# Hybrid S5 / short-conv block on eight cores: row-group scan inputs, token-major gates and output projections, split output weights, transposed merge, gate in quarters

## What was changed

- `scan_inputs`: the block-diagonal 128-row B matrix (zeroed, then filled by eight DMAs) is replaced by a dense one. Each matmul takes 32 rows of it, and the four matmuls of a real or imaginary part go to the row groups 0, 32, 64, 96 and to four different banks.
- rc and rs: natural layout, still plain float32, with the hidden rows stationary and 512 weight columns streaming.
- co and so: natural layout with split float32r operands. So 12 more weight units are split, and the activations `cv` and `y2` too.
- The merge is then token-major, and is transposed on TensorE (eight 128x128 transposes) before wo.
- gc units no longer stand between `powers` and `earlier`; one stands ahead of them, the others behind.
- The second half of gate is computed and finished in two quarters of 256 columns; the inverse root has one operation less.
- PSUM banks are given out by one table, and the ring of split tail weights has 7 slots instead of 6.

```diff
-    units += channels("gc", KD) + channels("gs", KS) + channels("rc", KD) + channels("rs", KD) + channels("bc", KD)
+    units += channels("gc", KD) + channels("gs", KS)
+    for name in ("rc", "rs"):
+        units += natural(name, 0, D) + natural(name, 1, D)
+    units += channels("bc", KD)
...
+        units += natural("co", half, D) + natural("so", half, SSM_W)
...
+TAIL = ("co", "so", "wo", "ple", "gate")
+SPLIT = ("x", "wu") + TAIL
 HALVED = (("x", 0), ("x", 1))
-NATURAL = ("wo", "ple", "gate")
+NATURAL = ("rc", "rs") + TAIL
...
+    RAW, RING, TAIL_RING = 14, 4, 7
...
+    BANKS = [(("u", b), (b,)) for b in range(7)] + [(("own_norm", 0), (7,)), (("u", 7), (0,)), (("gc", 0), (1,))]
+    BANKS += [(("u_t", 0), (4,))] + [((name, b), ((5, 6, 7, 4)[b % 4],)) for name in ("e_t", "v") for b in range(G // 4)]
+    BANKS += [(("gc", 1), (2,)), (("gs", 0), (3,)), (("bu", 0), (4, 5, 6, 7)), (("rc", 0), (0,)), (("rc", 1), (1,))]
+    BANKS += [(("rs", 0), (2,)), (("y", 0), (3,)), (("bu", 1), (4, 5, 6, 7)), (("rs", 1), (0,)), (("bc", 0), (1,))]
+    BANKS += [(("bc", 1), (2,)), (("xc", 0), (0,)), (("cc", 0), (4,)), (("xc", 1), (5,)), (("cc", 1), (6,))]
+    BANKS += [(("xc", 2), (7,)), (("cc", 2), (0,)), (("xc", 3), (1,)), (("cc", 3), (2,)), (("glu", 0), (3,))]
+    BANKS += [(("co", 0), (4,)), (("so", 0), (5,)), (("co", 1), (6,)), (("m_t", 0), (3,)), (("so", 1), (7,))]
+    BANKS += [(("wo", 0), (0,)), (("wo", 1), (1,)), (("m_t", 1), (4,)), (("ple", 0), (2,)), (("ple", 1), (3,))]
+    BANKS += [(("x1_t", 0), (5,)), (("x1_t", 1), (6,)), (("gate", 0), (7,)), (("gate", 1), (4,)), (("gate", 2), (0,))]
+    bank_of = dict(BANKS)
+    before_on_bank, last_on_bank = {}, {}
+    for job, used in BANKS:
+        before_on_bank[job] = list(dict.fromkeys(last_on_bank[b] for b in used if b in last_on_bank))
+        last_on_bank.update((b, job) for b in used)
...
+    PARTS = [slice(0, HALF), slice(HALF, HALF + HALF // 2), slice(HALF + HALF // 2, D)]
...
-        b_big = at("b_big", 160, [P, 2, PAIRS, P])
-        xt_hi = at("xt_hi", 168, [P, KD, NT], f32r)
+        b_c = at("b_c", 160, [P, 2, KS, P])
+        xt_hi = at("xt_hi", 180.5, [P, KD, NT], f32r)
...
+        cv_hi = at("cv_hi", 172, [P, KD, NT], f32r)
+        cv_lo = at("cv_lo", 196.5, [P, KD, NT], f32r)
+        y2_hi = at("y2_hi", 142, [P, KS, NT], f32r)
+        y2_lo = at("y2_lo", 126, [P, KS, NT], f32r)
...
+        def rotated_inputs(c, ri):
+            first = (2 * (c % 2) + ri) * NT
+            return banks[:, 4:8, first:first + NT]
+        def y_cols(c):
+            return slice(c * NT, (c + 1) * NT)
...
             def merged_hi(half):
-                act.wait_ge(merged_ready, half + 1)
-                S.activation(flat(m_hi[:, half_tiles(half)]), flat(sig_rc[:, half_tiles(half)]),
-                             ACT.Copy).then_inc(m_hi_done, 1)
+                job = ("m_t", half)
+                wait_side(act, job)
+                S.activation(flat(m_hi[:, half_tiles(half)]), ps(job), ACT.Copy).then_inc(m_hi_done, 1)
+            def conv_hi(pair):
+                k = slice(2 * pair, 2 * pair + 2)
+                act.wait_ge(z_ready, pair + 1)
+                S.activation(flat(cv_hi[:, k]), flat(cv[:, k]), ACT.Copy).then_inc(cv_hi_done, 1)
...
+            xc_copy(0)
+            xc_copy(1)
+            hi_tail("co", 0, 0)
+            conv_hi(0)
+            xc_copy(2)
+            hi_tail("co", 0, 2)
+            conv_hi(1)
+            xc_copy(3)
+            hi_tail("so", 0, 0)
+            conv_hi(2)
+            hi_tail("so", 0, 1)
+            conv_hi(3)
...
+            hi_tail("co", 1, 0)
+            act.wait_ge(y2_done, 1)
+            S.activation(flat(y2_hi[:]), flat(y2[:]), ACT.Copy).then_inc(y2_hi_done, 1)
             act.wait_ge(pt_loaded, 16)
             S.activation(flat(pt_hi[:]), flat(pt_raw[:]), ACT.Copy).then_inc(pt_hi_done, 1)
+            hi_tail("wo", 0, 0)
+            merged_hi(0)
             hi_tail("wo", 1, 1)
-            merged_hi(0)
-            hi_tail("wo", 1, 2)
             merged_hi(1)
             hi_tail("gate", 0, 1)
...
+            for part, cols in enumerate(PARTS):
+                if part == 0:
+                    wait_main(act, ("gate", 0))
+                else:
+                    act.wait_ge(gate_done, part)
+                S.activation(sig_e[:, cols], gate_ps(part), ACT.Sigmoid).then_inc(sig_e_ready, 1)
+                act.wait_ge(e_ready, part + 1)
                 S.activation(junk[:, cols], e_val[:, cols], ACT.Square,
-                             accum_out=ssq_e[:, half:half + 1]).then_inc(esq_done, 1)
+                             accum_out=ssq_e[:, part:part + 1]).then_inc(esq_done, 1)
...
-                yield V.tensor_single_scalar(b.bitcast(i32), a.bitcast(i32), 1, ALU.arith_shift_right)
-                ts(a, a, -0.5, ALU.mult)
-                yield ts(o.bitcast(i32), b.bitcast(i32), -1.0, ALU.mult, 1597463007.0, ALU.add)
+                ts(o.bitcast(i32), a.bitcast(i32), -0.5, ALU.mult, 1597463007.0, ALU.add)
+                yield ts(a, a, -0.5, ALU.mult)
...
+            conv(0)
+            lo_tail("co", 0, 0)
+            conv(1)
+            conv_lo(0)
+            lo_tail("co", 0, 2)
+            conv(2)
+            conv_lo(1)
+            lo_tail("so", 0, 0)
+            conv(3)
+            conv_lo(2)
+            lo_tail("so", 0, 1)
+            conv_lo(3)
             dve.wait_ge(glu_sig, 1)
-            V.tensor_tensor(y2[:], glu_gate[:], sgs[:], ALU.mult).then_inc(y2_ready, 1)
+            V.tensor_tensor(y2[:], glu_gate[:], sgs[:], ALU.mult).then_inc(y2_done, 1)
...
+            lo_tail("co", 1, 0)
+            dve.wait_ge(y2_hi_done, 1)
+            V.tensor_tensor(y2_lo[:], y2[:], y2_hi[:].bitcast(f32), ALU.subtract).then_inc(y2_ready, 1)
...
+            lo_tail("co", 1, 2)
             merge_conv(0)
+            lo_tail("co", 1, 3)
+            merge_ssm(0)
+            lo_tail("so", 1, 1)
+            merged_lo(0)
+            lo_tail("wo", 0, 0)
+            merge_conv(1)
             lo_tail("wo", 1, 0)
-            merge_ssm(0)
+            merge_ssm(1)
             lo_tail("wo", 0, 1)
-            merged_lo(0)
-            lo_tail("wo", 1, 1)
-            merge_conv(1)
-            lo_tail("wo", 0, 2)
-            merge_ssm(1)
-            lo_tail("wo", 1, 2)
             merged_lo(1)
             lo_tail("gate", 0, 1)
...
+            def native_rows(name, between):
+                for half in range(2):
+                    o = opened((name, half))
+                    for kk in range(KD // 2):
+                        u = (name, half, kk)
+                        wait_raw(pe, u)
+                        for j in range(2):
+                            k = 2 * kk + j
+                            last = M.matmul(o, own(k), slot(u)[:, half_cols(j)], start=(k == 0), stop=(k == KD - 1))
+                        last.then_inc(unit_used, 1)
+                        if (half, kk) in between:
+                            between[half, kk]()
...
-                for ri, name in enumerate(("bu_r", "bu_i")):
-                    o = open_side((name, c))
+                for ri in range(2):
+                    o = rotated_inputs(c, ri)
                     for i in range(4):
-                        last = M.matmul(o[:, i * NT:(i + 1) * NT], b_big[:, ri, 4 * c + i, :], u_f[:, c, :],
-                                        start=True, stop=True)
-                    last.then_inc(side_done, 1)
+                        rows_i = slice(32 * i, 32 * i + 32)
+                        last = M.matmul(o[:, i, :], b_c[rows_i, ri, c, :], u_f[rows_i, c, :], start=True, stop=True)
+                last.then_inc(side_done, 1)
...
             transposes(("u_t", 0), lambda i: u_own[:, i * P:(i + 1) * P])
+            channel_units("gc", 4, 5)
             pe.wait_ge(pw_ready, 1)
-            for b in range(4):
+            for b in range(8):
                 powers(b)
-            channel_units("gc", 4, 5)
-            for b in range(4, 8):
-                powers(b)
-            channel_units("gc", 5, 6)
             pe.wait_ge(u_ready, NPRIOR + 1)
-            for b in range(4):
+            for b in range(8):
                 earlier(b)
-            channel_units("gc", 6, 7)
-            for b in range(4, 8):
-                earlier(b)
-            channel_units("gc", 7, 8)
+            channel_units("gc", 5, 8)
...
+            def first_outputs():
+                opened(("y", 0))
+                outputs(0)
+                opened(("bu", 1))
+                scan_inputs(2)
+                scan_inputs(3)
+            native_rows("rc", {})
+            native_rows("rs", {(0, 0): first_outputs, (1, 0): lambda: outputs(1)})
+            channel_units("bc", 0, KD, {2: lambda: outputs(2)})
...
+            def merged_transposes(half):
+                pe.wait_ge(merged_ready, half + 1)
+                transposes(("m_t", half), lambda i: sig_rc[:, 4 * half + i, :])
```

(156 more changed lines are left out.)

89 lines of the change are left out of this document (36 added, 53 removed).

## What the kernel has to compute

```python
h    = rms_norm(x, pre_norm)
u_ssm, g_ssm, xc, bc, cc, g_conv, r_ssm, r_conv = split(h @ w_in)     # 1024 -> 512,512,1024 x6
y    = s5_ssm(u_ssm, ...)            # 32 groups x 16 channels, 64 complex states each
y    = gelu(y); y = y * sigmoid(y @ w_glu + b_glu) * silu(g_ssm)
y_a  = y @ w_ssm_out                                                  # 512 -> 1024
z    = bc * causal_dwconv(cc * xc, conv_w) * silu(g_conv)
y_b  = z @ w_conv_out                                                 # 1024 -> 1024
o    = (sigmoid(r_ssm) * y_a + sigmoid(r_conv) * y_b) @ w_o           # 1024 -> 1024
x    = x + rms_norm(o, post_norm)
e    = (p @ w_ple) * sigmoid(x @ w_ple_gate)                          # 256 -> 1024, 1024 -> 1024
out  = x + rms_norm(e, ple_norm)
```

## The kernel as it stood

| | value |
|---|---|
| median of 3 runs | 239.51 us (237.77 to 240.03) |
| profiled execution, its own time | 237.86 us |
| its span on the slowest core (core 2) | 236.0 us |
| cores' spans | 233.3 to 236.0 us |
| TensorE (PE) busy | 219.9 us, 93% |
| VectorE (DVE) busy | 172.9 us, 73% |
| ScalarE (ACT) busy | 73.3 us, 31% |
| DMA | 58.65 MB, 248 GB/s over the span |
| chain that ended last | PE 53%, DVE 26%, issue 2%, ACT 1% |
| granted clock, mean of core 2 | 0.975 |

### One profiled run, no edit

One profiled execution on the slowest core, in us unless ns is written; L12 is line 12 of the kernel. 1 busy time (PEld: TensorE's weight loads), 2 busy tenths in 40 slices (PEclk: granted clock), 3 DMA queues, 4 the chain that ended last, 5 costly groups with the idle time before them and its releaser, 6 DMA issues.

```text
span 236.0 us, 4255 instructions; the slowest of 8 cores (233.3 to 236.0 us)
## 1 busy us (share of the span) xinstructions
PE 219.9 (93%) x1702; PEld 203.6 (86%) x1702; DVE 172.9 (73%) x430; ACT 73.3 (31%) x114; POOL 5.3 (2%) x9
## 2 busy tenths in 40 slices
PE   8499999999989999999899999999999999997950
PEld 8378888888979999999899999999999999886840
DVE  0498999999891099999999996164441565989744
ACT  2476447310675413011010100010002460875520
POOL 1000000010005000000000000000000000000000
PEclk9769999999999999999999999999999999999995
DMA  5997696799999698489578697999999999940002
GB/s 97 278 342 269 189 284 249 230 322 294 314 337 366 155 320 289 144 278 287 163 231 284 220 296 248 276 271 328 335 348 328 340 343 284 329 183 0 0 0 89
DMA packets 17875, 58.65 MB, mean 248 GB/s; under 512 B 2112, under 2 KB 3264, under 8 KB 17856
## 3 DMA queue, kind: packets, MB, share of 16 engines
q1 hardware_dynamic: 17712, 58.34, 77.3%
q10 hardware_dynamic: 144, 0.05, 0.2%
HBM read 57.86 MB, written 0.52 MB: 247 GB/s over the span
## 4 chain that ended last, share of the span: by engine, by line
PE 53%; DVE 26%; issue 2%; ACT 1%; DVEq 0%; ACTq 0%
PE banks L1201 37%; DVE tree L629 4%; PE banks L1173 3%; PE banks L1175 3%; PE banks L1174 3%; PE banks L1268 3%; PE banks L1252 2%; DVE rot L629 2%; PE banks L1277 1%; DVE rot L963 1%; DVE ring_lo L629 1%; DVE turn_r L789 1%; DVE turn_i L792 1%; DVE dbl_a L787 1%; DVE dbl_a L790 1%
## 5 line engine op out<-in xcount | busy, mean ns | idle before, releaser
L1201 PE MATMUL banks<-hx,raw 128*128 128x128 f32 (+1 forms) x832 | 95.0, 275 | 0.0
L1201 PEld LDWEIGHTS banks<-hx,raw 128*128 128x128 f32 x832 | 93.8, 191 | 0.8 <-issue 0.4
L457 ACT ACTIVATE ring_hi<-raw 128x1024 fp32r<-128x1024 f32 (+1 forms) x28 | 27.4, 994 | 22.8 <-DMA raw<-in_x_blocks 10.7
L629 DVE TENSOR_TENSOR ring_lo<-raw,ring_hi 128x1024 fp32r<-128x1024 f32 (+1 forms) x28 | 31.7, 1145 | 3.1 <-ACT ring_hi L457 2.5
L1173 PE MATMUL banks<-wu_hi,ring_hi 128*128 128x512 f32 x64 | 26.3, 411 | 3.5 <-DVE wu_lo L635 2.9
L1174 PE MATMUL banks<-wu_lo,ring_hi 128*128 128x512 f32 x64 | 25.9, 404 | 0.0
L1175 PE MATMUL banks<-wu_hi,ring_lo 128*128 128x512 f32 x64 | 25.8, 404 | 0.0
L1173 PEld LDWEIGHTS banks<-wu_hi,ring_hi 128*128 128x128 f32 x64 | 12.6, 197 | 7.0 <-issue 3.1
L1175 PEld LDWEIGHTS banks<-wu_hi,ring_lo 128*128 128x128 f32 x64 | 12.6, 197 | 2.7
L1174 PEld LDWEIGHTS banks<-wu_lo,ring_hi 128*128 128x128 f32 x64 | 12.6, 197 | 2.6
L1201 PE MATMUL banks<-cv,raw 128*128 128x128 f32 x128 | 14.6, 275 | 0.0
(11 more groups left out here) (160 smaller groups left out, 289.5 us busy)
## 6 DMA issues: line engine op xcount, KB each, us to landing
raw<-in_w_units SPq DMA_DIRECT2D x88, 512.0 KB, 7.9
rows_x<-in_x_rows SPq DMA_DIRECT2D x8, 512.0 KB, 7.1
raw<-in_x_blocks SPq DMA_DIRECT2D x6, 512.0 KB, 11.8
raw<-in_x_blocks SPq DMA_DIRECT2D x4, 256.0 KB, 9.7
hx<-in_x_ext SPq DMA_DIRECT2D x1, 520.0 KB, 9.3
b_big<-in_b_blk SPq DMA_DIRECT2D x8, 64.0 KB, 3.4
post_row<-in_post_norm SPq DMA_DIRECT2D x1, 512.0 KB, 7.6
ple_row<-in_ple_norm SPq DMA_DIRECT2D x1, 512.0 KB, 10.2
```

Source lines behind the costliest of these rows:

```text
L457: S.activation(hi[:, cols], slot(u)[:, cols], ACT.Copy).then_inc(hi_done, 1)
L629: return V.tensor_tensor(o, a, b, op)
L1201: last = M.matmul(o[:, cols], w[:, at_k:at_k + P], moving(k), start=(k == 0), stop=(k == k_count - 1))
```

## On the chip

New time over old: 0.9695, so faster.

| | before | changed |
|---|---|---|
| median of 4 runs | 238.92 us | 231.61 us (230.51 to 232.73) |
| ratio | | 0.9695, 95% interval 0.9624 to 0.9765 |
| span of the profiled execution, slowest core | 236.0 us | 228.7 us |
| median span of the 8 cores | 234.6 us | 228.1 us |

The kernel is 3.1% faster.

A forecast was written before the change was run, and what follows sets the result against it. From about 113 us to the end of gate TensorE's list of work was taken to set the end, unless VectorE fails to supply it. Savings of 11 us, less costs given back, net -7.7 from 239.5: 232.0 us, range 227.5 to 236.5.

The forecast's parts named there:

- Rates read from the trace: TensorE: plain 128-column matmul 0.223 us, split group of three 0.69 us; co saves 3.4 us, so 1.7, eight transposes add 1.
- Row groups overlap about threefold, as column groups do: Scan inputs: if row groups overlap as the outputs' column groups do, the inputs fall from 7.9 to about 2.8 us.
- All 5 us of it reach the end, since TensorE hardly waits from 113 us on: Scan inputs: the 5 us saved counts in full, because TensorE's work list sets the end.
- Powers and earlier without filler cost 0.5 us of waits for ScalarE: At powers and earlier: without filler, TensorE waits for ScalarE's evictions, costing 0.5 us.
- rc and rs token-major save 0.5 us: At rc and rs: fewer, longer matmuls stream the same columns; 28.6 us become 27.5 to 29, saving 0.5.
- VectorE's queue gives back 1.2 us at the fourth wo unit and 1.5 before the residual: Around wo: VectorE's queue is nearly as long as TensorE's work, so stalls of 1.2 and 1.5 us.
- The quarter at the end and two operations less give 1.3 us: End of gate: halving sigmoid, product and square behind the last matmul saves 0.9 us; two operations fewer save 0.4.

## Looking back

### Why the prediction was right, and which steps missed

The forecast was 232.0 us; the kernel took 231.6 against 238.9 before (ratio 0.9695). What made it faster is a shorter list of work on TensorE (219.9 to 209.7 us busy), together with an earlier start of VectorE's chain of states, without which most of the gain would have been lost in a wait and in the slower clock behind it. With the gc units put back between `powers` and `earlier` (the matmuls that prepare that chain), and all else as changed, the time from the first gc matmul to the end was 177.5 us, against 171.0 in the changed kernel and 178.2 before.

- **Rates read from the trace: held.** A plain 128-column matmul was put at 0.223 us, a group of three split 512-column ones at 0.69 us, and co with so at 5.1 us less (its own 14.3 and 11 us for co, and half of that for so, give 4.9), plus transposes. The stage went from 21.4 to 17.0 us with one of the two groups of transposes (0.44 us) in it, so by 4.8 without it. With co and so unsplit it took 20.6 us.
- **Row groups overlap about threefold, as column groups do: held.** The estimate was 7.9 to 2.8 us. Scan inputs with all 128 rows took 3.6 us for 32 records, 7.2 in all, and 2.2 us in 32-row groups, 3.2-fold. The Trainium skill, "TensorE: Matmul & The Clock Gate", section "Why this matters for your kernels", reports 3.07-fold for four 32-row tiles of 512 columns; the 3.2-fold of these with 128 columns agrees.
- **All 5 us of it reach the end, since TensorE hardly waits from 113 us on: missed.** Half of the scan inputs run at about 91 us, ahead of a point where TensorE waits for VectorE. With the overlap undone the kernel lost 3.6 us up to glu and not 5: 1.3 before the second scan inputs, where it first filled the wait of 1.05 us, and 2.3 behind them. With the gc units back as well, undoing it did not move the second scan inputs at all (55.1 us after the first gc matmul both times), and behind them it cost 2.3 us.
- **Powers and earlier without filler cost 0.5 us of waits for ScalarE: missed, in sign and size.** No wait for ScalarE is in the trace: the gc unit now ahead of powers fills the 1.1 us for which TensorE had waited for them, and ScalarE's eight evictions (4.03 us) keep up. (On five of the eight cores TensorE stood still for 0.4 to 1.4 us ahead of the last two matmuls of `earlier`; the profile names no engine for it, and the cause stays open.) What counts is that the last `earlier` ends 20.2 us after the first gc matmul and not 24.4, so the states are ready 4 us sooner. Put back, the gc units cost 6.5 us to the end: 3.8 until the second scan inputs, and 2.5 more until glu, because TensorE, with waits of 2.8 and 1.3 us close together, was granted half its clock (1.2 GHz; from 108.3 to about 115 us on one core, and on all four cores at one of these waits).
- These two misses are one: the sum counted TensorE's work, where a wait in the middle decides whether work saved ahead of it counts. Up to glu the sum had -5.0 (scan inputs -5, rc and rs -0.5, fillers +0.5), and -6.1 was measured. That it came so near is partly luck: the reordering, booked as a cost of 0.5 us, was what let the scan inputs' saving through.
- **rc and rs token-major save 0.5 us: held.** Their 32 plain 512-column matmuls take 28.1 us (15.65, 7.19 and 5.25 from start to the next job's start), where 128 of 128 columns at 0.223 us are 28.5.
- **VectorE's queue gives back 1.2 us at the fourth wo unit and 1.5 before the residual: held.** Measured 1.15 and 1.6 us (the second wait grew from 0.8 to 2.4). With co and so unsplit the first was gone and the second back at 0.8, and the stage took 16.1 us instead of 18.7.
- **The quarter at the end and two operations less give 1.3 us: half held.** From the last matmul to the end the median went from 8.2 to 7.4 us. The quarters' 256-column matmuls cost 0.3 us more, and on four of the eight cores the clock fell to 0.5 for a while behind the longer wait for the residual (core 0: 0.80 to 0.84 on average between 203 and 212 us, where core 2 had 1.00), which added some 0.6 us there. As a median the stage shrank by only 0.3 us. That the clock falls for this reason was not tried by itself; but where that wait was 0.8 us, in the kernel before and with co and so unsplit, it fell there on none of twelve cores, and with co and so unsplit the stage took 21.5 us.

### What to carry to other kernels

A saving on the busiest engine counts only after the last point where that engine waits for another; so list its waits first, and for each saving ahead of one ask whether the other engine's chain gets earlier too. Filler work of the bottleneck between the links of another engine's chain delays that chain (here three units of 1.8 us made it start 3.8 us later): put it ahead of the chain or behind it, where the bottleneck would wait. Waits of the bottleneck close together can cost its clock too: with 2.8 and 1.3 us of them it lost another 2.5 us. When work is moved to an idle engine, walk through its queue in order: the average had room for 14 us more, and still stalls of 1.15 and 1.6 us came where the queue was dense.

### What the runs showed of the hardware

- TensorE's granted clock fell to 0.5 (1.2 GHz) at two waits of 2.8 and 1.3 to 1.8 us with 0.65 us of work between, on all four cores, and was still down for some microseconds in which TensorE worked: second scan inputs that came 3.8 us later cost 6.3 us up to glu. At waits of 0.5 and 1.8 us in the same place two of six cores fell and four did not; at one of 1.1 us none of eight did.
- With the scan inputs at all 128 rows the granted clock was 0.81 on all eight cores from about 218 us until it fell at the end (219 to 230 us on core 5); in the changed kernel it was 0.81 on none.
- Plain float32 with the activations stationary and 512 columns streaming costs 0.86 us per matmul, some 4% less than the same product as four 128-column matmuls with the weights stationary (0.89 us). The orientation is nearly free here; the split into three matmuls brings the gain (0.69 us).
